# A routed-expert stage: the fourth one-hot operand made on ScalarE token by token, and twelve gathered-row dots moved to the one-hot stretch

**Trace summary.** The page is one execution under the profiler, slowest core; times in us unless marked ns, Lnnn a source line. Parts: engine busy times, 40 slices in busy tenths (PEclk is TensorE's granted clock), DMA queues, the critical chain, the costliest instruction groups (busy, mean ns, idle before and its releaser), DMA issues. The chain is left out here.

```text
span 3254.3 us, 50751 instructions
## 1 busy us (share of the span) xinstructions
PE 3125.5 (96%) x17340; PEld 2845.4 (87%) x17340; DVE 2665.0 (82%) x4848; ACT 1001.1 (31%) x1462; POOL 1085.1 (33%) x840
## 2 busy tenths in 40 slices
PE   7999998999789999999999999799999999999998
PEld 7999977999789999999999999688888888888877
DVE  5444543898989999999999986699999999999964
ACT  5545532112222222343333322222222222222242
POOL 1111110110255555444444463333333343333300
PEclk9999998999999999999999999899999999999999
DMA  4211142112499999999999998999999999999911
GB/s 119 62 53 51 47 145 78 37 44 64 163 321 290 282 291 284 302 321 326 330 322 318 329 361 292 335 368 345 363 345 362 344 357 352 360 347 356 339 50 59
DMA packets 405709, 806.62 MB, mean 248 GB/s; under 512 B 36192, under 2 KB 260080, under 8 KB 398192
## 3 DMA queue, kind: packets, MB, share of 16 engines
q0 software_dynamic: 110592, 402.70, 36.5%
q1 hardware_dynamic: 273136, 302.08, 28.3%
q10 hardware_dynamic: 21888, 100.67, 7.7%
HBM read 690.84 MB, written 114.50 MB: 247 GB/s over the span
## 5 line engine op out<-in xcount | busy, mean ns | idle before, releaser
L1516 POOL DMA_INDIRECT h<-in_peer_u,ga_rows x384 | 565.6, 1473 | 632.7 <-DVE ea_acc L1979 458.4
L158 PE MATMUL re_banks<-x_rest_hi,ea_uhi 128*128 128x384 f32 x2048 | 698.8, 341 | 41.7 <-DVE ea_ulo L1844 40.6
L160 PE MATMUL re_banks<-x_rest_hi,ea_ulo 128*128 128x384 f32 x2048 | 697.8, 341 | 0.0
L159 PE MATMUL re_banks<-x_rest_lo,ea_uhi 128*128 128x384 f32 x2048 | 691.1, 337 | 0.0
L1516 POOL DMA_INDIRECT eo_ring<-in_peer_v,ga_rows x384 | 406.9, 1060 | 685.3 <-DVE h L2299 626.2
L2299 DVE SCALAR_TENSOR_TENSOR h<-eo_ring,eo_share,h 128x1024 f32<-128x1024 f32 x384 | 491.2, 1279 | 0.0
L1979 DVE CUSTOM_DVE_ANT_0 h<-h,x_plain 128x1024 f32<-128x1024 f32 x384 | 454.3, 1217 | 28.0 <-DMA h<-in_peer_u,ga_rows 27.7
L158 PEld LDWEIGHTS re_banks<-x_rest_hi,ea_uhi 128*128 128x128 f32 x2048 | 386.8, 189 | 49.6 <-issue 40.2
L159 PEld LDWEIGHTS re_banks<-x_rest_lo,ea_uhi 128*128 128x128 f32 x2048 | 387.0, 189 | 0.0
L160 PEld LDWEIGHTS re_banks<-x_rest_hi,ea_ulo 128*128 128x128 f32 x2048 | 385.2, 188 | 0.0
L2224 ACT ACTIVATE eo_phi<-eo_prod 128x512 fp32r<-128x512 f32 x192 | 121.6, 634 | 788.0 <-DVE eo_prod L2273 710.5
(11 more groups left out here) (361 smaller groups left out, 5695.3 us busy)
## 6 DMA issues: line engine op xcount, KB each, us to landing
ea_raw<-in_peer_u SPq DMA_DIRECT2D x512, 128.0 KB, 6.2
x_region<-in_peer_v SPq DMA_DIRECT2D x128, 512.0 KB, 10.5
act_scratch<-ea_stage ACTq DMA_DIRECT2D x128, 384.0 KB, 4.8
w_scratch<-x_region ACTq DMA_DIRECT2D x24, 2048.0 KB, 9.9
x_region<-w_scratch SPq DMA_DIRECT2D x16, 1536.0 KB, 11.0
x_region<-act_scratch SPq DMA_DIRECT2D x16, 1536.0 KB, 15.2
eo_wt<-w_scratch SPq DMA_DIRECT2D x16, 1536.0 KB, 10.8
eo_at<-act_scratch SPq DMA_DIRECT2D x16, 1536.0 KB, 15.0
```

The source lines that it names most:

```text
L158: nc.tensor.matmul(out, w[0], x[0], start=first, stop=False)
L159: nc.tensor.matmul(out, w[0], x[1], start=False, stop=False)
L160: return nc.tensor.matmul(out, w[1], x[0], start=False, stop=last)
L1516: nc.gpsimd.indirect_dma_start(out=dst, out_offset=None, in_=table, in_offset=bass.IndirectOffsetOnAxis(ap=self.rows[:, m % GT, m // GT:m ...
```

**Timings so far.**

| | before |
|---|---|
| median of three executions | 3257.89 us |
| the profiled execution, its time | 3255.99 us |
| its span | 3254.3 us |
| TensorE matmul busy | 3125.5 us (96%) |
| VectorE busy | 2665.0 us (82%) |
| ScalarE busy | 1001.1 us (31%) |
| GpSimd busy | 1085.1 us (33%) |
| mean DMA rate | 248 GB/s |
| mean granted clock of TensorE | 0.986 of full speed |

**Task.**

```python
def one(xb):
    q = (xb @ w_q).reshape(blk, PEER_HEADS, 2, PEER_DHALF)
    s = jnp.einsum('thpc,hpnc->thpn', q, keys32)
    sv, si = lax.top_k(s, PEER_TOPK)
    cand = sv[:, :, 0, :, None] + sv[:, :, 1, None, :]           # 16 x 16 sums
    cidx = si[:, :, 0, :, None] * N_SUBKEYS + si[:, :, 1, None, :]
    cs, ci = lax.top_k(cand.reshape(...), PEER_TOPK)
    eidx = jnp.take_along_axis(cidx.reshape(...), ci, axis=-1)
    g = jax.nn.softmax(cs, axis=-1)
    u = U[eidx]
    act = jax.nn.gelu(jnp.einsum('thkd,td->thk', u, xb))
    return jnp.einsum('thk,thkd->td', (g * act), V[eidx])
```

**Patch.** ScalarE, which had no part in the one-hots, makes the fourth operand of each batch (second one-hot times the low half of the weight) with eight activations of 128 elements per partition, one per token, each with a scale of one number per partition. VectorE's multiply makes only the third operand, half as many elements, and VectorE copies the low halves of a half turn into a small fp32 tile first. TensorE waits for both makers. Twelve dots leave the last four of the early steps (6, 6, 6, 6 becomes 3, 3, 3, 3), and the twelve turns take 13 dots each in place of 12. VectorE's loop over the turns becomes two rounds of six turns written out, with one copy of the collected dots per round.

```diff
--- before.py
+++ after.py
@@ -1597,9 +1597,10 @@
 
 
 RING = 6
-DOTS_SUB = 6
-DOTS_FIRST = (0, 0, 0, 0, 0, 0, 2, 6, 6, 6, 6, 6)
-DOTS_BATCH = (2, 1, 2, 1)
+DOTS_TURN = 13
+TURNS = RING
+DOTS_FIRST = (0, 0, 0, 0, 0, 0, 2, 6, 3, 3, 3, 3)
+DOTS_BATCH = (2, 1, 2, 1, 2, 2, 2, 1)
 DOTS_STEP = (3, 3, 3, 3, 3, 3, 3, 3)
 NARROW = 4
 CANDS = NARROW * K + (K - NARROW) * NARROW
@@ -1639,8 +1640,9 @@
     sub = region[:, 6656:7168].bitcast(F16).rearrange("p (n x) -> p n x", x=K * QUAD)
     si = si_of(region)
     picks = sb("picks", [128, 4, TD], F16)
-    cur = high("cur", [128, 2, NB, 4, BATCH], F16)
-    acc = high("acc", [128, max(2 * DOTS_SUB, sum(DOTS_STEP))])
+    cur = high("cur", [128, 2, NB, 3, BATCH], F16)
+    lower = high("lower", [128, 2, SUB])
+    acc = high("acc", [128, max(TURNS * DOTS_TURN, sum(DOTS_STEP))])
     wt = region[:, 0:2 * NK * SUB].rearrange("p (u j t) -> p u j t", u=2, t=SUB)
     ring = [P.h[:, GT + r] for r in range(RING)]
     pa = banks[:, 0:4].rearrange("p (u n) c -> p u n c", u=2)
@@ -1653,19 +1655,19 @@
     u_t, hi_done, lo_done, summed, gelued = map(s, ("u_t", "hi", "lo", "summed", "gelued"))
     made, self_ok, shifted, exped, rows_ready, rows_t, picks_hi, picks_done = map(
         s, ("made", "self", "shifted", "exped", "rows", "rows_t", "picks_hi", "picks_done"))
-    cur_ready, onehot, scaled, w_summed, w_ready = map(
-        s, ("cur", "onehot", "scaled", "w_summed", "w"))
+    cur_ready, onehot, scaled, lowered, w_summed, w_ready = map(
+        s, ("cur", "onehot", "scaled", "lowered", "w_summed", "w"))
     Q_DENSE = 2
     W0 = GT + ND * Q_DENSE
     T_STEP = 4
     Q_W = NSUB // 2
     TAIL = NK // 4 - 1
     Q_REST = TAIL - W0 - Q_W
-    PER_A, PER_W = sum(DOTS_STEP), 2 * DOTS_SUB
-    DOTS_A, DOTS_W = ND * PER_A, NSUB * DOTS_SUB
+    PER_A, PER_W = sum(DOTS_STEP), TURNS * DOTS_TURN
+    DOTS_A, DOTS_W = ND * PER_A, Q_W * DOTS_TURN
     DOTS_F = sum(DOTS_FIRST)
     DOTS_REST = (PICKS - DOTS_F - DOTS_A - DOTS_W) // (4 * Q_REST)
-    assert DOTS_F + DOTS_A + DOTS_W + DOTS_REST * 4 * Q_REST == PICKS and sum(DOTS_BATCH) == DOTS_SUB
+    assert DOTS_F + DOTS_A + DOTS_W + DOTS_REST * 4 * Q_REST == PICKS and sum(DOTS_BATCH) == DOTS_TURN and Q_W % TURNS == 0
     assert PER_A % RING == 0 and PER_W % RING == 0 and len(DOTS_STEP) == 4 * Q_DENSE
 
     def at_block(q, r):
@@ -1676,9 +1678,9 @@
 
         return x.rearrange("p c (e x) -> p e c x", x=32)
 
-    def over_n(x):
-
-        return x.rearrange("p x (q a t) -> p x q a t", a=1, t=PAIR).broadcast_to([128, 2, BATCH // PAIR, NK, PAIR])
+    def over_n(x, n):
+
+        return x.rearrange("p x (q a t) -> p x q a t", a=1, t=PAIR).broadcast_to([128, n, BATCH // PAIR, NK, PAIR])
 
     with nc.Block() as block:
         @block.gpsimd
@@ -1774,6 +1776,17 @@
                                      pw[:, q % 2].rearrange("p t j -> p j t"), ACT.Copy,
                                      scale=1.0 / G_SCALE).then_inc(w_ready, 1)
 
+            def lower_one_hots(i, v, c):
+
+                b = (i * 2 + v) * NB + c
+                e.wait_ge(w_summed, b * 2 + 2)
+                e.wait_ge(onehot, b + 1)
+                for t in range(BATCH):
+                    one = lambda x: hot[:, c % 2, x, t // PAIR, :, t % PAIR]
+                    last = nc.scalar.activation(one(3), one(1), ACT.Copy,
+                                                scale=lower[:, v, c * BATCH + t:c * BATCH + t + 1])
+                last.then_inc(lowered, 1)
+
             def quad(q, after_hi=lambda r: None):
                 for r in range(4):
                     hi(*at_block(q, r + 2))
@@ -1804,12 +1817,16 @@
                 quad(i * Q_DENSE + GT, lambda r: exponentials(i + GT) if r == 2 else None)
                 quad(i * Q_DENSE + (GT + 1), lambda r: copy_picks(i) if r == T_STEP + 2 - 4 else None)
             with e.Fori(0, Q_W) as i:
+                lower_one_hots(i, 0, 0)
                 for r in range(4):
                     hi(*at_block(i + W0, r + 2))
                     for n in range(ND_N):
                         gelu(*at_block(i + W0, r + 1), n)
                         if n == ND_N - 1:
                             store(*at_block(i + W0, r + 1))
+                        b = r * ND_N + n + 1
+                        if b < 2 * NB:
+                            lower_one_hots(i, b // NB, b % NB)
                         for q in range(2):
                             weights(i, r // 2, ((r % 2) * ND_N + n) * 2 + q)
                     if r % 2 == 1:
@@ -1822,7 +1839,7 @@
                 for n in range(ND_N):
                     gelu(TAIL, r, n)
                 store(TAIL, r)
-            e.wait_ge(ga.dots_ready, 1 + ND + Q_W)
+            e.wait_ge(ga.dots_ready, 1 + ND + Q_W // TURNS)
             e.wait_ge(ga.dotted, PICKS)
             nc.scalar.activation(ga.dots[:], ga.dots[:], ACT.Gelu_apprx_tanh).then_inc(ga.dots_gelu, 1)
 
@@ -1966,12 +1983,11 @@
                 b = (i * 2 + v) * NB + c
                 e.wait_ge(w_summed, b * 2 + 2)
                 e.wait_ge(scaled, b + 1)
-                one, spots, parts = hot[:, c % 2], over_n(cur[:, v, c, 0:2]), over_n(cur[:, v, c, 2:4])
+                one, spots, parts = hot[:, c % 2], over_n(cur[:, v, c, 0:2], 2), over_n(cur[:, v, c, 2:3], 1)
                 numbers = iota[:].rearrange("p (x q n) t -> p x q n t", x=1, q=1).broadcast_to(list(spots.shape))
                 v_.tensor_tensor(one[:, 0:2], numbers, spots, ALU.is_equal).then_inc(onehot, 1)
                 e.wait_ge(onehot, b + 1)
-                v_.tensor_tensor(one[:, 2:4], one[:, 1:2].broadcast_to(list(parts.shape)), parts,
-                                 ALU.mult).then_inc(scaled, 1)
+                v_.tensor_tensor(one[:, 2:3], one[:, 1:2], parts, ALU.mult).then_inc(scaled, 1)
 
             def dot(m, r, before, dst):
 
@@ -2049,24 +2065,31 @@
                 o.close()
             dense_picks(Order(e, self_ok, PER, ND - 1, first.n), ND - 1, False)
             e.wait_ge(picks_done, ND + 1)
-            with e.Fori(0, Q_W) as i:
-                m = 0
-                e.wait_ge(ga.dots_ready, i + (ND + 1))
+
+            def one_hot_turn(i, z, m):
                 for v in range(2):
                     n = i * 2 + v
                     v_.tensor_copy(cur[:, v].rearrange("p c x t -> p x c t"),
-                                   picks[:, :, bass.ds(n * SUB, SUB)].rearrange("p x (c t) -> p x c t", t=BATCH)
+                                   picks[:, 0:3, bass.ds(n * SUB, SUB)].rearrange("p x (c t) -> p x c t", t=BATCH)
                                    ).then_inc(cur_ready, 1)
-                    e.wait_ge(cur_ready, n + 1)
+                    v_.tensor_copy(lower[:, v], picks[:, 3, bass.ds(n * SUB, SUB)]).then_inc(cur_ready, 1)
+                    e.wait_ge(cur_ready, n * 2 + 2)
                     for u in range(2):
                         after_next = at_block(i + W0, 2 * v + u + 2)
                         turn(*after_next)
                         for c in range(2 * u, 2 * u + 2):
                             one_hots(i, v, c)
-                            m = dots(i, PER_W, DOTS_F + DOTS_A, m, DOTS_BATCH[c])
+                            m = dots(z, PER_W, DOTS_F + DOTS_A, m, DOTS_BATCH[v * NB + c])
                             if c == 2 * u:
                                 lo(*after_next)
-                keep_dots(i, PER_W, DOTS_F + DOTS_A)
+                return m
+
+            with e.Fori(0, Q_W // TURNS) as z:
+                m = 0
+                e.wait_ge(ga.dots_ready, z + (ND + 1))
+                for x in range(TURNS):
+                    m = one_hot_turn(z * TURNS + x, z, m)
+                keep_dots(z, PER_W, DOTS_F + DOTS_A)
             m = DOTS_F + DOTS_A + DOTS_W
 
             def some_dots():
@@ -2100,6 +2123,7 @@
             def weights(n, c):
                 b = n * NB + c
                 e.wait_ge(scaled, b + 3)
+                e.wait_ge(lowered, b + 1)
                 for q in range(2):
                     e.wait_ge(w_ready, b * 2 + q + 1)
                     for t in range(QUAD):
```

**After the run.** Run time went up by 1.2%.

The kernel after takes 3295.23 us (median of four executions, 3291.18 to 3297.71) against 3257.80 us for the kernel before: the ratio is 1.0117, 95% interval 1.0105 to 1.0129. It is 37.4 us slower.

What follows compares the result with a forecast made beforehand. VectorE was taken to set the pace of the twelve turns, TensorE after the change; 3258 - 25 (turns) - 12 (early steps) = 3221 us, 8 times in 10 between 3200 and 3245 us, chance of faster 0.90.

Steps and rivals of the forecast that it cites:

- the term that was to save 25 us: Twelve turns: each was to fall from 43.5 to 41.4 us, 2.1 us x 12 = 25 us saved.
- The gain in the early steps, 12 us: Early steps: TensorE waits 15.1 us for low parts behind dots; twelve dots fewer free 14 us of VectorE, counted as 12.
- What VectorE loses and gains in a turn, 43.5 to 40.6 us: Each turn: VectorE loses about 4.5 us of multiplies, gains one dot (1.2) and two small copies (0.3), less a saved copy.
- What an activation of 128 elements costs, 0.26 us: Each turn: a line through two longer activations gives 0.26 us each; 64 of them add 17 us to ScalarE's 16.7.
- It stays off the path.: Each turn: ScalarE is busy under 34 of 41 us, with a product's length of slack ahead of the matmuls reading its activations.
- The strongest way to the other side, 3301 us: Turns: short activations cost nearly 0.49 us, ScalarE needs 48 us a turn, ending at about 3301 us; chance of slower 0.07.
- TensorE's pace, 41.2 us, with jitter 41.4 us a turn: Turns: TensorE then bounds the turn near 41.2 us; with two engines so close some jitter remains, giving 41.4 us.
- The transfers of a turn, 356 GB/s, just under the 363 of a later stretch: Each turn: transfers plus one 0.5 MB gather ask for 356 GB/s, just under the 363 that a later stretch carries.
- ScalarE's own time: Rival in the follow-ups: ScalarE's list is too long for a turn wherever it waits; turn near 48 us, 3285 to 3300 us.

**Why the prediction was wrong.**

The forecast was 3221 us, faster; the kernel took 3295.2, slower than 3257.8. The main cause of the slower kernel is a ring between VectorE's and ScalarE's lists, closed by the eight activations: ScalarE's high part of a block stands behind eight activations that wait for VectorE's comparison, and VectorE's next comparison stands behind a low part that waits for that high part. It made a turn of four blocks 48.2 us where it took 43.7, twelve times: the term that was to save 25 us cost 54. With only the activations' wait for the comparison taken away (they read a constant in place of the one-hot, and all 768 still run), the kernel took 3236.9 us, 58.4 less.

- **The gain in the early steps, 12 us.** Right in its mechanism, low in its size. From 860 to 960 us TensorE's wait for low parts fell from 15.1 to 2.4 us, and with the dots moved alone the twelve turns began 16.0 us earlier (14.7 to 21.3 us in the six kernels that share these early steps; why they differ is open). The kernel with ScalarE's part undone took 3249.6 us: the dots return part of their gain in the turns, where each turn is 0.6 us longer with one dot more.
- **What VectorE loses and gains in a turn, 43.5 to 40.6 us.** Right. Its busy time in a turn fell from 42.4 to 39.5 us (387.7 and 327.6 of 400 us, times the turn), 2.9 us as forecast, and the halved multiply took 692 ns in place of 1225 (4.3 us a turn, forecast 4.5). But the engine's work was no longer what a turn is made of.
- **What an activation of 128 elements costs, 0.26 us.** Not the fault, though low: one lasts 427 ns, and eight in a row take 2.36 us from start to start of the next group, 0.295 us each, where 2.1 us was counted. With 19 us of them a turn ScalarE is busy for 71% of the stretch; it had room. The Trainium skill, page "ScalarE: Activation LUTs", section "What ACT_TABLE_LOAD costs", gives 186 ns + 0.833 ns an element, 93 ns more for an operand with one number per partition, and an overlap of 93 ns between neighbours. By that page the spacing would be 186 + 107 + 93 - 93 = 293 ns, as an estimate, and this trace agrees with 295; for the recorded length of one the page's sum is 386 ns, again an estimate, and the trace has 427; the measurement decides.
- **"It stays off the path."** This is the step that failed. It compared busy time with the length of a turn, and it looked for slack only between the activations and the matmuls that read them (that held nearly: TensorE waited 7.9 us for them). It did not ask what stands behind the activations in ScalarE's list. Two things do, the copies of the sums and the high part of the next block, and both have an engine waiting. VectorE waited 82.5 us for the high part in 520 us, 5.4 before, which is 7.7 us of each turn of 48.2, and the way from the comparison to the low part, 2.36 + 0.95 + 1.05 us, is longer than the multiply and the two dots that VectorE has to do meanwhile.
- **The strongest way to the other side, 3301 us.** Near in time, wrong in its reason; that its turn of 48 us and the measured 48.2 agree is chance. It had ScalarE full, with activations of 0.49 us each. ScalarE was idle for 29% of the stretch, and an activation took 0.295 us.
- **TensorE's pace, 41.2 us, with jitter 41.4 us a turn.** Nearly right. With one activation of the same 1024 elements in place of eight, TensorE's matmuls fill 395.4 of 400 us, four rounds in a row take 41.6 us, and the mean turn is 42.4. Part of the difference is one standstill of 5.7 us in front of VectorE's copy at the head of the seventh turn, where the written-out loop starts over; the profile names nothing that it waited for. So writing the turns out, of which a saving was counted, took away ten copies of 0.17 us and twelve gaps of 0.4 (4.9 us in all), and put in a gap of 5.7. That kernel took 3228.2 us, 7 us over the forecast.
- **The transfers of a turn, 356 GB/s, just under the 363 of a later stretch.** No sign against it: in that same kernel the rate was 347 GB/s at 42.4 us a turn, and VectorE waited 5.7 of 520 us for gathered rows.

What the runs tell of the rivals. TensorE's largest new wait, 50.0 us for the copies of sums, is a symptom: with the high part put ahead of the activations and of the copies, so that every second pair of copies stood further back, TensorE's matmuls no longer waited for copies and the kernel took 3245.1 us. With the copies put ahead of the activations that wait vanished too, and the kernel took 3247.8 us with a turn of 44.2; its 4.1 us a turn would fit either reading, as the vanished wait was 4.6 us a turn. ScalarE's own time is not it: without the wait for the comparison the same activations left it 49.5 us to spare in front of the GELUs. With eight activations replaced by one, ScalarE waited even longer for the comparison (141.9 us against 116.9) and the kernel took 3228.2 us. With ScalarE's part undone and the dots left where they were moved, it took 3249.6 us, so neither the dots nor the written-out loop is the loss. So it is the length of the way round the ring that sets the turn, and each piece that leaves the way shortens it, until TensorE's own pace is met. The pieces are not all told apart: in the kernel with the high part moved, VectorE still waited 38.9 us for it, and how much of that is a late GELU and how much a late comparison was not isolated.

**What to carry to other kernels.**

Work put on an engine with time to spare is in the way of everything behind it in that engine's list; ask which of those items another engine waits for, and whether the new work itself waits for that engine. If so it is a ring, and its length (the new work, what stands behind it, what the other engine does until it feeds the new work again) is compared with the turn, not the busy time. Put what others wait for ahead of the new work, and count it in instructions as well as elements: one activation of 1024 elements took up 1.06 us of ScalarE's list where eight of 128 took 2.36.

**What the runs showed of the hardware.**

- Activations of 128 elements with a scale of one number per partition follow one another at 0.295 us though each is recorded as 0.427: start-to-start spacing, not the mean duration of one, is what a row of them costs.
- Half as many fp16 elements in VectorE's multiply took 692 ns against 1225, 56% and not half.
